# Attention in a hybrid encoder: the large unit's sigmoid in two parts, with a copy of a turned block between them

## The chip, the cores and the metric

The kernel runs on one core of a Trainium2 chip. The metric is the device time of one execution in microseconds. Before the change the median of three runs is 2853.37 us (2853.1 to 2854.35). The core's engines run side by side, each through its own queue in order, and wait for each other by semaphores: PE (matmuls), ACT (activations and copies), DVE (elementwise work and scans), POOL (masks, some elementwise work), and SP, which issues most DMAs.

## The reference

The program is a two-layer encoder over 1024 rows of 1024 columns with 16 meta rows ahead: a gated delta layer with a feed-forward part, a shared projection to keys and values, then a stick-breaking attention layer with its own feed-forward part. The change touches only the attention. For a block of 128 queries and a head of 64 it computes

```python
z = jnp.einsum('bhqd,bhkd->bhqk', q_blk, k) * scale
log_keep = jnp.where(visible, log_beta - z, 0.0)          # log(1 - sigmoid(z))
log_w = log_beta + lax.cumsum(log_keep, axis=3, reverse=True) - log_keep
w = jnp.where(visible, jnp.exp(log_w), 0.0)
return jnp.einsum('bhqk,bhkd->bhqd', w, v)
```

that is, each key's weight is its sigmoid times the product of (1 - sigmoid) over the later visible keys. The kernel takes 1 - sigmoid(z) = sigmoid(-z), forms the running product from the last key backwards, and weighs differences of neighbouring values with it, which gives the same sum.

## The kernel before

The 16 heads are worked through as 8 pairs. A pair has 16 units, one for each head of the two and block of 128 queries, in the order of UNITS: even units are the large ones (blocks 7, 7, 6, 6, 5, 5, 4, 4: 1040, 912, 784 and 656 keys wide), odd units the small ones (blocks 0, 0, 1, 1, 2, 2, 3, 3: 144 to 528 wide). In this text unit u means number u of its pair, and the next pair's unit 0 follows unit 15.

Each unit goes through five steps on four engines:

- scores (L2794, PE): two matmuls for each piece of its keys, cut where a bank of 512 columns of PSUM ends. A unit of 1040 has pieces of 280, 512 and 248; 912 has 512 and 400; 784 has 512 and 272; 656 has 328 and 328. The last matmul raises t_z.
- kept (L1623, ACT): waits for t_z, writes sigmoid(-z/8) of the whole unit from PSUM to SBUF in one instruction, raises t_kp.
- unseen (POOL, L1192): waits for t_kp, sets the unseen keys of the last 128 columns to 1, raises t_km. POOL does this in the order of the units.
- scan (DVE, L2234): waits for t_km, forms the running product from the last column to the first, raises t_p. Also in the order of the units.
- turn (L2829, PE): waits for t_p, transposes the unit's blocks into one of two PSUM banks, up to four blocks at a time, and take_turned (L1631, ACT) copies them to SBUF and raises t_ca. Small units of blocks 0 to 2 and all units with one entry in TURNS need one turn, the others two, block 7 three. A turn waits until the copy of the turn two before it is done, because they share a bank. Below, (u, g) is turn g of unit u.

Then weigh (L2845, PE) multiplies the turned weights with the values, and DVE's outputs (L2302) add the result to the pair's output.

The order is written out by hand. PE's is in slot (L2863): in the slot of unit U it does turn (U, 0), the scores of unit U + 3, turn (U, 1), then, in slots 0, 3, 4, 7, 8 and so on, the weighing of unit U - 1, and turn (U, 2). Scores of unit U wait until the sigmoid of unit U - 2 is done, since they use the same banks. ACT's order (L1670) in a slot is the copy of (U, 0), the sigmoid of U + 3, the further copies of U, in slots 9 to 11 the copy of the next pair's values, and in slot 4 the copy of the last pair's result:

```python
take_turned(unit, 0)
if unit + 3 < PAIRS * NU:
    kept(unit + 3)
for g in range(1, parts):
    take_turned(unit, g)
```

In an odd slot the sigmoid is that of a large unit, in an even slot that of a small one. In the last pair no values are turned, and ACT copies two blocks of the output projection's weights in slots 5 and 7, whose low parts DVE forms behind its scans.

Of the kernel before, what the change touches and what calls it, by code (L numbers as in the profile page):

```python
# [8 lines left out]
ACT = mybir.ActivationFunctionType  # L9
# [20 lines left out]
PAIRS = 8  # L30
# [34 lines left out]
def level_blocks(b):  # L65
# [9 lines left out]
UNITS = [(h, i) for big in (7, 6, 5, 4) for h in range(2) for i in (big, 7 - big)]  # L75
NU = len(UNITS)
TURNS = [[(0, 1)], [(0, 2)], [(0, 3)], [(0, 3), (3, 1)], [(0, 4), (4, 1)], [(0, 4), (4, 2)], [(0, 4), (4, 3)],
         [(0, 3), (3, 3), (6, 2)]]
V_PARTS = [(0, 4), (4, 4), (8, 1)]
V_SLOT = {9: 0, 10: 1, 11: 2}  # L80
# [22 lines left out]
def last_turn(U):  # L103

    return TURN_NO["P", U, len(TURNS[UNITS[U % NU][1]]) - 1]


def z_place(U):

    u = U % NU  # L110
    n = META + 128 * (UNITS[u][1] + 1)
    return {7: 232, 4: 184, 3: 1272}.get(UNITS[u][1], 0 if u % 2 == 0 else 1536), n


X_OF = [0, 4, 1, 2, 5, 3, 6]
# [82 lines left out]
def trunk(nc, x, meta_tokens, gdn_norm_g, gdn_w_in, gdn_conv_w, gdn_a_log, gdn_dt_bias, gdn_onorm_g,  # L198
# [23 lines left out]
    with ctx:  # L222
        def sem(name):
            return ctx.enter_context(nc.semaphore(name))
# [279 lines left out]
        with ExitStack() as a:  # L504
# [6 lines left out]
            NT, Kde, V, U, attn, Qd, Kd = ([None, None] for _ in range(7))  # L511
# [119 lines left out]
        def step_done(p, i):  # L631

            return STEP_NO[p, i] + 1

        t_load = [sem("t_load0"), sem("t_load1")]
        (t_vload, t_hi, t_lo, t_zero, t_z, t_kp, t_km, t_p, t_tr, t_ca, t_pv, t_ot, t_oh, t_ol) = (
            sem(f"t_{n}") for n in "vload hi lo zero z kp km p tr ca pv ot oh ol".split())
        PSf = PS[:, :, :].rearrange("p b n -> p (b n)")

        def keys_of(j):  # L640

            return (KL0, KH0, QS0) if j == 0 else (set_o if j % 2 else set_e)
# [11 lines left out]
        def dV_of(j):  # L654

            return dV12[j % 2] if j else dV0

        def P_of(U):

            return (PB, Psm)[U % 2][U // 2 % 2]  # L660

        def PT_of(U):

            return (PTb, PTs)[U % 2][U // 2 % 2]

        def tail_of(U):

            return 512 if U % 2 else 1024
# [258 lines left out]
        def _(pool):  # L927
# [259 lines left out]
            def unseen(unit):  # L1187

                n = z_place(unit)[1]
                last = P_of(unit)[:, n - 128:n]  # L1190
                pool.wait_ge(t_kp, unit + 1)
                pool.affine_select(out=last, in_=last, compare_op=ALU.is_ge, fill=1.0, base=-1,  # L1192
                                   pattern=[[-1, 128]], channel_multiplier=1).then_inc(t_km, 1)
# [25 lines left out]
        def _(act):  # L1219
            def hi(s, count):  # L1220

                act.wait_ge(raw_in[s], count)
                act.activation(WH[s][:, :], raw[s][:, :], ACT.Copy).then_inc(w_hi, 1)

            def hi_scaled(s, count):

                act.wait_ge(w_gain, count)
                act.activation(WH[s][:, :], raw[s][:, :], ACT.Copy).then_inc(w_hi, 1)
# [378 lines left out]
            def high_part(l):  # L1607

                b, n = l % 2, L if l < 16 else SEQ
                if l // 8 == 1:  # L1610
                    return
                done = TAKEN0[P_KV] + 3 * (l + 1) if l < 16 else TAKEN0[P_Q] + 2 * (l - 15)
                act.wait_ge(taken, done)
                if l > 1:
                    act.wait_ge(stored[b], stored_by(l - 2))
                act.activation(partH[b][:, 0:n], obuf[:, b, 0:n], ACT.Copy).then_inc(t_hi, 1)

            for l in range(23):
                high_part(l)
                if l < 20:  # L1620
                    hi_scaled(6 + l % 4, 32 + l + 5)

            def kept(U):  # L1623

                z0, n = z_place(U)
                act.wait_ge(t_z, U + 1)
                if U > 3:
                    act.wait_ge(t_tr, last_turn(U - 4) + 1)
                act.activation(P_of(U)[:, 0:n], PSf[:, z0:z0 + n], ACT.Sigmoid, scale=-0.125).then_inc(t_kp, 1)

            def take_turned(U, g):  # L1631

                k0, nb = TURNS[UNITS[U % NU][1]][g]
                n = TURN_NO["P", U, g]
                act.wait_ge(t_tr, n + 1)
                if U > 3:
                    act.wait_ge(t_pv, U // 4 * 2 - 1 + U % 2)
                if n == last_turn(U):
                    act.wait_ge(t_zero, 6)
                    act.activation(PT_of(U)[0:META, tail_of(U):tail_of(U) + 32], PS[0:META, 4 + n % 2, 128 * nb + 96:128 * nb + 128], ACT.Copy)  # L1640
                act.activation(PT_of(U)[:, 128 * k0:128 * (k0 + nb)], PS[:, 4 + n % 2, 0:128 * nb], ACT.Copy).then_inc(t_ca, 1)

            def take_values(j, g):

                k0, nb = V_PARTS[g]
                n = TURN_NO["V", j, g]
                rows = META if g == 2 else 128
                act.wait_ge(t_tr, n + 1)
                act.wait_ge(t_zero, 2 if j == 0 else 10)
                if j > 2:  # L1650
                    act.wait_ge(t_pv, NU // 2 * (j - 1))
                act.activation(dV_of(j)[0:rows, k0:k0 + nb, :].rearrange("p k (q c) -> p k q c", c=64)[:, :, 0:4:3, :],
                               PS[0:rows, 4 + n % 2, 0:128 * nb].rearrange("p (k q c) -> p k q c", q=2, c=64),
                               ACT.Copy).then_inc(t_ca, 1)

            def pair_result(j):

                act.wait_ge(t_ot, 4 * (j + 1))
                if j == 5:
                    for b in range(2):  # L1660
                        act.wait_ge(stored[b], stored_by(22 + b))
                act.activation(XH[:, j, META:L], oT[:, :], ACT.Copy).then_inc(t_oh, 1)

            kept(0)
            take_values(0, 0)
            take_values(0, 1)
            kept(1)
            take_values(0, 2)
            kept(2)
            high_part(23)  # L1670
            for unit in range(PAIRS * NU):
                j, u = divmod(unit, NU)
                parts = len(TURNS[UNITS[u][1]])
                take_turned(unit, 0)
                if unit + 3 < PAIRS * NU:
                    kept(unit + 3)
                for g in range(1, parts):
                    take_turned(unit, g)
                if j < PAIRS - 1:
                    if u in V_SLOT:  # L1680
                        take_values(j + 1, V_SLOT[u])
                    if u == 4 and j:
                        pair_result(j - 1)
                elif u == 4:
                    pair_result(j - 1)
                elif u in (5, 7):
                    hi(u // 2 - 2, 16 * (P_O.slot0[u // 2 - 2] + 1))
# [26 lines left out]
        def _(dve):  # L1714
# [514 lines left out]
            def scan(U):  # L2229

                n = z_place(U)[1]
                dve.wait_ge(t_km, U + 1)
                P = P_of(U)[:, 0:n][:, ::-1]
                dve.tensor_tensor_scan(P, P, P, 1.0, ALU.mult, ALU.bypass).then_inc(t_p, 1)  # L2234
# [97 lines left out]
        def _(pe):  # L2332
# [119 lines left out]
            for c in range(NC):  # L2452
                m = pe.matmul(PS[0:C, 6, 16 * c:16 * c + 16], abT[:, c * C:(c + 1) * C], pick[:, :], start=True, stop=True)
# [340 lines left out]
            def scores(U):  # L2794

                j, u = divmod(U, NU)
                h, i = UNITS[u]
                KL, KH, QS = keys_of(j)
                z0, n = z_place(U)
                q = QS[h][:, 128 * i:128 * i + 128]  # L2800
                if u in (0, 2):
                    pe.wait_ge(t_load[u // 2], 96 * (j + 1))
                if U > 1:
                    pe.wait_ge(t_kp, U - 1 if u else U)
                c0 = 0
                while c0 < n:
                    c1 = min(n, c0 + 512 - (z0 + c0) % 512)
                    z = PSf[:, z0 + c0:z0 + c1]
                    pe.matmul(z, q, KL[h][:, c0:c1], start=True, stop=False)
                    m = pe.matmul(z, q, KH[h][:, c0:c1], start=False, stop=True)  # L2810
                    c0 = c1
                m.then_inc(t_z, 1)

            def turn_values(j, g):
# [48 lines left out]
            def slot(U):  # L2863

                j, u = divmod(U, NU)
                parts = len(TURNS[UNITS[u][1]])
                turn(U, 0)
                if U + 3 < PAIRS * NU:
                    scores(U + 3)
                if parts > 1:  # L2870
                    turn(U, 1)
                if U and (U - 1) % 4 > 1:
                    weigh(U - 1)
                if parts > 2:
                    turn(U, 2)
                if u in V_SLOT and j < PAIRS - 1:
                    turn_values(j + 1, V_SLOT[u])
# [116 lines left out]
```

## Time and profile before

| | before |
|---|---|
| median of three runs | 2853.37 us |
| profiled execution, its own time | 2855.62 us |
| its span | 2853.9 us |
| PE busy | 2760.0 us (97%) |
| PE weight loads (PEld) busy | 2503.1 us (88%) |
| DVE busy | 1970.0 us (69%) |
| ACT busy | 1078.1 us (38%) |
| POOL busy | 1223.0 us (43%) |
| first and last sigmoid of the attention start at | 1793.7 and 2073.8 us |

The busy time of PE is of pipelined matmuls with modelled ends: of two in a row the second starts before the first has ended, so that a short wait can hide in it. The weight load of a matmul (PEld) runs ahead of it and shows such a wait more plainly. The page's shares are means over stages that differ; the attention is a tenth of the span.

### The profile page before, as it was taken

The numbers are of one execution on the slowest core, as the hardware profiler recorded it, in microseconds if no ns is written. First come the engines' busy times: TensorE is split into PE (matmuls) and PEld (weight loads), VectorE is DVE, ScalarE is ACT, GpSimd is POOL, SyncE is SP. The second block draws the span as 40 slices with busy tenths as digits, with TensorE's granted clock in tenths as the row PEclk, the third lists the DMA queues.
The fourth block names the chain that finished last, engine by engine and source line by source line (L and its number), as shares of the span: only waits on it lengthen the run. The fifth ranks groups of instructions, "written<-read, shape, count | busy, mean of one in ns | idle before, by whom it ended". The sixth has DMA issues, their size and how long they took to land. (4 is left out here: it accounts for less than half of the span.)

```text
span 2853.9 us, 48644 instructions
## 1 busy us (share of the span) xinstructions
PE 2760.0 (97%) x19450; PEld 2503.1 (88%) x19450; DVE 1970.0 (69%) x2494; ACT 1078.1 (38%) x1938; POOL 1223.0 (43%) x1058
## 2 busy tenths in 40 slices
PE   8999999999999999999999999899999999999998
PEld 7999998888989999999998998788887888887776
DVE  6766536666468777777777444577747988888777
ACT  5222224544444322333434101466734333334333
POOL 3000025554155656655762001233334765664665
PEclk9999999999999999999999999999999999999999
DMA  4333332231302232234432325544310233225432
GB/s 128 91 90 83 90 125 93 94 112 55 88 8 86 97 112 99 93 134 147 150 124 77 140 90 168 156 108 106 83 60 30 96 111 111 96 96 183 152 129 89
DMA packets 215995, 298.40 MB, mean 105 GB/s; under 512 B 9915, under 2 KB 151372, under 8 KB 215772
## 3 DMA queue, kind: packets, MB, share of 16 engines
q1 hardware_dynamic: 205194, 257.01, 28.8%
q0 software_dynamic: 10368, 38.21, 3.9%
q8 instruction: 156, 2.56, 0.4%
q14 instruction: 67, 0.55, 0.1%
q10 hardware_dynamic: 210, 0.07, 0.0%
HBM read 212.08 MB, written 83.19 MB: 103 GB/s over the span
## 5 line engine op out<-in xcount | busy, mean ns | idle before, releaser
L2083 DVE TENSOR_TENSOR RL<-RAW,RH 128x512 fp32r<-128x512 f32 (+1 forms) x408 | 410.8, 1007 | 217.0 <-ACT RH L1497 215.5
L1497 ACT ACTIVATE RH<-RAW 128x512 fp32r<-128x512 f32 (+1 forms) x408 | 249.0, 617 | 691.2 <-POOL RAW L1123 265.7
L2759 PE MATMUL PS<-QP,RH 128*128 128x512 f32 x1584 | 495.9, 394 | 0.0
L2762 PE MATMUL PS<-QP,RH 128*128 128x260 f32 x1584 | 416.5, 284 | 0.0
L2761 PE MATMUL PS<-QP,RH 128*128 128x260 f32 x1584 | 416.3, 284 | 0.0
L2759 PEld LDWEIGHTS PS<-QP,RH 128*128 128x128 f32 x1584 | 299.6, 189 | 67.8
L2759 PE MATMUL PS<-QP,RL 128*128 128x512 f32 x792 | 313.4, 396 | 16.6 <-DVE QP L2144 13.0
L2761 PEld LDWEIGHTS PS<-QP,RH 128*128 128x128 f32 x1584 | 301.5, 190 | 0.0
L2762 PEld LDWEIGHTS PS<-QP,RH 128*128 128x128 f32 x1584 | 301.0, 190 | 0.0
L1123 POOL TENSOR_TENSOR RAW<-RAW 128x512 f32<-128x512 f32 (+1 forms) x136 | 208.2, 1531 | 152.3 <-DVE RL L2083 147.0
L2340 PE MATMUL PS<-YH,WL 128*128 128x348 f32 (+1 forms) x744 | 241.6, 325 | 2.9 <-DVE WL L1718 2.9
L2342 PE MATMUL PS<-YH,WH 128*128 128x348 f32 (+1 forms) x744 | 239.9, 322 | 0.0
L2341 PE MATMUL PS<-YL,WH 128*128 128x348 f32 (+1 forms) x744 | 239.5, 322 | 0.0
L2761 PE MATMUL PS<-QP,RL 128*128 128x260 f32 x792 | 225.8, 285 | 13.8 <-DVE QP L2144 5.3
L2762 PE MATMUL PS<-QP,RL 128*128 128x260 f32 x792 | 225.1, 284 | 0.0
L2759 PEld LDWEIGHTS PS<-QP,RL 128*128 128x128 f32 x792 | 149.8, 189 | 54.0 <-issue 17.8
L988 POOL DMA_DIRECT2D s_in<-obuf x32 | 30.8, 961 | 332.0 <-ACT obuf L1282 332.0
L1123 POOL TENSOR_TENSOR RAW<-TS,RAW 128x512 f32<-128x512 f32 (+1 forms) x68 | 93.2, 1371 | 185.1 <-DVE RL L2083 184.7
L2117 DVE TENSOR_TENSOR sg<-PS,sg 128x520 f32<-128x520 f32 (+1 forms) x240 | 161.2, 684 | 8.7 <-POOL ua L1136 6.4
L2761 PEld LDWEIGHTS PS<-QP,RL 128*128 128x128 f32 x792 | 150.9, 191 | 15.9 <-issue 10.7
L2117 DVE TENSOR_TENSOR ua<-PS,ua 128x520 f32<-128x520 f32 (+1 forms) x240 | 160.7, 683 | 3.7 <-PE PS L2759 3.6
L2234 DVE TENSOR_TENSOR_SCAN PB<-PB 128x1040 f32<-128x1040 f32 (+3 forms) x64 | 123.1, 1924 | 47.3 <-POOL PB L1192 46.2
(375 smaller groups left out, 6987.4 us busy)
## 6 DMA issues: line engine op xcount, KB each, us to landing
RAW<-in_ffn_w_gate_up SPq DMA_DIRECT2D x44, 1024.0 KB, 5.2
s_in<-obuf POOLq DMA_DIRECT2D x32, 520.0 KB, 4.4
raw<-in_gdn_w_in SPq DMA_DIRECT2D x32, 512.0 KB, 4.1
RAW<-in_ffn_w_down SPq DMA_DIRECT2D x16, 1024.0 KB, 5.5
QF<-s_a SPq DMA_DIRECT2D x12, 1040.0 KB, 8.1
QF<-s_a SPq DMA_DIRECT2D x12, 1024.0 KB, 6.5
s_a<-ua SPq DMA_DIRECT2D x22, 520.0 KB, 2.8
s_a<-ua SPq DMA_DIRECT2D x22, 512.0 KB, 3.2
```

The costliest lines, as they stand in the source:

```text
L988: pool.dma_start(s_in_w[t:t + 1].rearrange("t p c j -> p (t c) j"), obuf[:, j % 2, :].rearrange("p (c j) -> p c j", j=C)).then_inc(stored[ ...
L1123: pool.tensor_tensor(out, a, b, op).then_inc(m.f_sum[0], 1)
L1497: act.activation(m.RH[n % m.ring][:, 0:kn, :], m.weight_block(p, i), ACT.Copy).then_inc(m.f_hi[0], 1)
L2083: dve.tensor_tensor(m.RL[n % m.ring][:, 0:kn, :], m.weight_block(p, i), m.RH[n % m.ring][:, 0:kn, :].bitcast(F32), ALU.subtract).then_inc( ...
L2117: dve.tensor_tensor(m.parts(m.out_block(p, w)), z, m.parts(m.out_block(p, r)), ALU.add).then_inc(m.f_d[0], 1)
L2234: dve.tensor_tensor_scan(P, P, P, 1.0, ALU.mult, ALU.bypass).then_inc(t_p, 1)
L2340: pe.matmul(PS[:, bank, 0:n], wl, xh, start=(k == 0), stop=False)
L2341: pe.matmul(PS[:, bank, 0:n], wh, xl, start=False, stop=False)
L2342: m = pe.matmul(PS[:, bank, 0:n], wh, xh, start=False, stop=(k == KT - 1))
L2759: done = pe.matmul(acc, w, x, start=first, stop=last)
L2761: pe.matmul(acc[:, 0, :], w, x[:, 0, :], start=first, stop=last)
L2762: done = pe.matmul(acc[:, 1, :], w, x[:, 1, :], start=first, stop=last)
```

## The change

PE's order of work stays as it is, and so do POOL's and DVE's. The scores of an even (large) unit raise one more semaphore, t_za, with the last matmul of the piece before the last. The sigmoid of a large unit becomes two instructions: kept_first, which waits for t_za and takes all pieces but the last, and kept, which waits for t_z, takes the last piece and raises t_kp. Small units keep one.

ACT's order in an odd slot becomes: the copy of (U, 0), the first part of the sigmoid of U + 3, the further copies of U (units 13 and 15 have one), the copy of (U + 1, 0) where taken_early says so, and then the last part of the sigmoid. taken_early holds for units 2, 4, 6 and 8 of a pair, and in the last pair for 10 and 12 too. In an even slot the copy of (U, 0) is left out where it was taken early, and the copy of (U, 1) now stands ahead of the small unit's sigmoid.

```diff
+def z_pieces(U):
+    z0, n = z_place(U)
+    edges = [0] + [e - z0 for e in range(0, 4096, 512) if z0 < e < z0 + n] + [n]
+    return list(zip(edges, edges[1:]))
...
+            def kept_first(U):
+
+                z0, c1 = z_place(U)[0], z_pieces(U)[-1][0]
+                act.wait_ge(t_za, U // 2 + 1)
+                if U > 3:
+                    act.wait_ge(t_tr, last_turn(U - 4) + 1)
+                act.activation(P_of(U)[:, 0:c1], PSf[:, z0:z0 + c1], ACT.Sigmoid, scale=-0.125)
+
             def kept(U):
 
                 z0, n = z_place(U)
+                c0 = 0 if U % 2 else z_pieces(U)[-1][0]
                 act.wait_ge(t_z, U + 1)
-                if U > 3:
+                if U % 2 and U > 3:
                     act.wait_ge(t_tr, last_turn(U - 4) + 1)
-                act.activation(P_of(U)[:, 0:n], PSf[:, z0:z0 + n], ACT.Sigmoid, scale=-0.125).then_inc(t_kp, 1)
+                act.activation(P_of(U)[:, c0:n], PSf[:, z0 + c0:z0 + n], ACT.Sigmoid, scale=-0.125).then_inc(t_kp, 1)
...
+            def taken_early(U):
+
+                j, u = divmod(U - 1, NU)
+                return 0 < U < PAIRS * NU and U % 2 == 0 and len(TURNS[UNITS[u][1]]) == 1 and (u not in V_SLOT or j == PAIRS - 1)
...
-                take_turned(unit, 0)
-                if unit + 3 < PAIRS * NU:
-                    kept(unit + 3)
-                for g in range(1, parts):
-                    take_turned(unit, g)
+                ahead_one = unit + 3 < PAIRS * NU
+                if unit % 2:
+                    take_turned(unit, 0)
+                    if ahead_one:
+                        kept_first(unit + 3)
+                    for g in range(1, parts):
+                        take_turned(unit, g)
+                    if taken_early(unit + 1):
+                        take_turned(unit + 1, 0)
+                    if ahead_one:
+                        kept(unit + 3)
+                else:
+                    if not taken_early(unit):
+                        take_turned(unit, 0)
+                    take_turned(unit, 1)
+                    if ahead_one:
+                        kept(unit + 3)
+                    for g in range(2, parts):
+                        take_turned(unit, g)
...
+                    if U % 2 == 0 and k == len(pieces) - 2:
+                        m.then_inc(t_za, 1)
                 m.then_inc(t_z, 1)
```

## Rows read from the trace of the kernel before

**Rows 1.** Busy time by engine, one steady pair: us, busy and instructions, clock, DMA
```profile
1899.95:1933.50 33.55, 31.96 (x331) 27.86 (x330) 24.70 (x21) 23.43 (x64) 10.86 (x16) 1.00 0.49 112
```

**Rows 2.** Waits, 1830 to 2060 us: us in total, times, longest
```profile
PEld PS L2840 <- ACT PTb L1641: 15.1, 34, 0.7
```

**Rows 3.** Timeline of PEld, one steady pair: start, us, idle before, releaser
```profile
1902.50 0.31 PEld L2840 LDWEIGHTS PS<-ident,PS 128*128 128x128 f32 x3 [0.32 <-ACT PTb L1641]
...
1910.33 0.14 PEld L2840 LDWEIGHTS PS<-ident,PB 128*128 128x128 f32 x1 [0.66 <-ACT PTs L1641]
...
1910.81 0.31 PEld L2840 LDWEIGHTS PS<-ident,PS 128*128 128x128 f32 x3 [0.28 <-ACT PTb L1641]
...
1918.91 0.20 PEld L2840 LDWEIGHTS PS<-ident,PB 128*128 128x128 f32 x2 [0.73 <-ACT PTb L1641]
...
1919.59 0.14 PEld L2840 LDWEIGHTS PS<-ident,PS 128*128 128x128 f32 x1 [0.36 <-ACT PTb L1641]
...
1927.30 0.20 PEld L2840 LDWEIGHTS PS<-ident,PS 128*128 128x128 f32 x2 [0.53 <-ACT PTb L1641]
```

**Rows 4.** Timeline of PE, same pair
```profile
1920.79 1.97 PE L2856 MATMUL PS<-PTb,dV 128*64 128x128 f32 x32
...
1922.77 0.66 PE L2840 MATMUL PS<-ident,PB 128*128 128x128 f32 x4
...
1925.61 0.60 PE L2840 MATMUL PS<-ident,PB 128*128 128x128 f32 x4
...
1930.25 0.66 PE L2840 MATMUL PS<-ident,PB 128*128 128x128 f32 x4
...
1933.74 0.60 PE L2840 MATMUL PS<-ident,PB 128*128 128x128 f32 x4
```

**Rows 5.** Timeline of ACT, same pair
```profile
1909.02 1.04 ACT L1629 ACTIVATE PB<-PS 128x1040 f32<-128x1040 f32 x1 [0.47 <-PE PS L2810]
...
1918.38 0.48 ACT L1641 ACTIVATE PTb<-PS 128x384 f32<-128x384 f32 x1
...
1920.89 0.93 ACT L1629 ACTIVATE PB<-PS 128x912 f32<-128x912 f32 x1 [0.49 <-PE PS L2810]
1923.47 0.60 ACT L1641 ACTIVATE PTb<-PS 128x512 f32<-128x512 f32 x1 [1.64 <-PE PS L2840]
1923.96 0.39 ACT L1629 ACTIVATE PS<-PS 128x272 f32<-128x272 f32 x1
```

**Rows 6.** ACT's groups by shape, 1833 to 2067 us: busy, mean ns, idle before
```profile
L1629 ACT ACTIVATE PB<-PS 128x784 f32<-128x784 f32 x14 | 11.4, 813 | 1.2 <-PE PS L2810 1.2
...
L1629 ACT ACTIVATE PS<-PS 128x400 f32<-128x400 f32 x14 | 6.8, 488 | 0.0
```

**Rows 7.** Timeline of POOL, same pair
```profile
1921.97 0.29 POOL L1192 TENSOR_SCALAR_AFFINE_SELECT PB<-PB 128x128 f32<-128x128 f32 x1 [0.88 <-ACT PB L1629]
```

**Rows 8.** Timeline of DVE, same pair
```profile
1922.29 2.06 DVE L2234 TENSOR_TENSOR_SCAN PB<-PB 128x912 f32<-128x912 f32 x1 [0.44 <-POOL PB L1192]
...
1930.27 1.79 DVE L2234 TENSOR_TENSOR_SCAN PB<-PB 128x784 f32<-128x784 f32 x1
```

**Rows 9.** Timeline of DVE, first pair
```profile
1813.64 2.32 DVE L2234 TENSOR_TENSOR_SCAN PB<-PB 128x1040 f32<-128x1040 f32 x1 [1.96 <-POOL PB L1192]
```

**Rows 10.** Timeline of PE, first pair
```profile
1795.33 0.37 PE L2825 MATMUL PS<-ident,dvT 128*16 128x128 f32 x1 [2.79 <-ACT dVp L1652]
...
1816.11 0.52 PE L2840 MATMUL PS<-ident,PB 128*128 128x128 f32 x3 [1.05 <-DVE PB L2234]
```

**Rows 11.** Timeline of PE, last pair
```profile
2062.46 0.44 PE L2840 MATMUL PS<-ident,PS 128*128 128x128 f32 x2 [1.24 <-ACT PTb L1641]
```

**Rows 12.** Busy time by engine in stretches around two gaps of PE (columns as in Rows 1)
```profile
1796.00:1801.40 5.40, 5.35 (x13) 4.20 (x14) 1.96 (x2) 0.00 (x1) 1.59 (x1) 0.50 0.09 35
...
1811.10:1813.20 2.10, 0.53 (x5) 0.28 (x4) 0.58 (x1) 2.10 (x4) 1.22 (x5) 1.00 1.04 317
1813.20:1818.00 4.80, 3.58 (x21) 2.49 (x22) 3.30 (x3) 3.60 (x12) 4.25 (x10) 1.00 0.97 271
```

More of the change, by code:

```diff
@@ L635, in trunk @@
         t_load = [sem("t_load0"), sem("t_load1")]
+        t_za = sem("t_za")
         (t_vload, t_hi, t_lo, t_zero, t_z, t_kp, t_km, t_p, t_tr, t_ca, t_pv, t_ot, t_oh, t_ol) = (
@@ L1662, in pair_result @@
                 act.activation(XH[:, j, META:L], oT[:, :], ACT.Copy).then_inc(t_oh, 1)
+            def taken_early(U):
+                j, u = divmod(U - 1, NU)
+                return 0 < U < PAIRS * NU and U % 2 == 0 and len(TURNS[UNITS[u][1]]) == 1 and (u not in V_SLOT or j == PAIRS - 1)
+            kept_first(0)
             kept(0)
@@ L1668, in _ @@
             take_values(0, 2)
+            kept_first(2)
             kept(2)
@@ L2804, in scores @@
                     pe.wait_ge(t_kp, U - 1 if u else U)
-                c0 = 0
-                while c0 < n:
-                    c1 = min(n, c0 + 512 - (z0 + c0) % 512)
+                pieces = z_pieces(U)
+                for k, (c0, c1) in enumerate(pieces):
                     z = PSf[:, z0 + c0:z0 + c1]
@@ L2810, in scores @@
                     m = pe.matmul(z, q, KH[h][:, c0:c1], start=False, stop=True)
-                    c0 = c1
+                    if U % 2 == 0 and k == len(pieces) - 2:
+                        m.then_inc(t_za, 1)
                 m.then_inc(t_z, 1)
```

## The prediction, made before the result was known

> **What bounds the kernel now.** I first read the busy time by stretch. The attention lasts from about 1790 to 2080 us, and the six pairs from the second to the seventh repeat to a hundredth: 33.55 us each, PE busy 31.96, DVE 24.70, ACT 23.43, POOL 10.86 [rows 1]. PE is the bound, and a microsecond on it is a microsecond of the kernel, since the mill behind it is PE's too. The list of waits then says what PE waits for inside a pair: ACT's copies of turned blocks, and nothing else of size [rows 2]. PEld's timeline places these waits (the loads run ahead of the matmuls and show a wait whole): 0.32 us ahead of turn (11,0), 0.66 and 0.28 ahead of (14,1) and (15,0), 0.73 and 0.36 ahead of (2,2) and (3,0), 0.53 ahead of (7,0) [rows 3]. Together 2.88 us a pair, some 20 us in all: that is what any change of ACT's order can win. Last, the timelines of PE, ACT, POOL and DVE around each place, because ACT's order also decides when a sigmoid is done, and from there the way is mask, scan, turn. No scan bounds PE in these six pairs: that of unit 6 ends at 1924.35 and its turn starts at 1925.61 [rows 4, 8]. A scan's end reaches PE 0.15 us later (1813.64 + 2.32 to 1816.11, where PE does wait for one) [rows 9, 10], so unit 6 has 1.11 us to spare.
>
> **The change part by part.** I follow PE's shift, pair by pair; minus is earlier. Durations: an ACT instruction's successor starts about 0.1 us before it ends (1923.47 + 0.60 against 1923.96) [rows 5]; of the new shapes, 792 columns are taken as 0.82 us from the row of 784 (0.813), 400 and 272 as the small sigmoids of those widths, 0.49 [rows 6] and 0.39 [rows 5]; a split so costs ACT some 0.05 us more in all, bounded by 0 and 0.1 (the overlap).
>
> *Slots 13 to 15 (no early copy; the second turned block of 13 and 15 goes between the parts).* The sigmoid of the next unit 0 started at 1909.02, after 0.47 idle for its scores [rows 5]. Its first 792 columns are ready a last piece earlier: start 1908.79, the copy of (13,1) at 1909.51 to 1909.84, in place of 1910.28. PE's (14,1) moves from 1910.34 to 1909.90. But ACT then has the 248 columns at 1909.75 and the copy of (14,0) at 1910.01, only 0.18 sooner, and (15,0) waits for that one: 1910.66 in place of 1910.82. Shift -0.16. Bounds: 0 (ACT gains nothing) and -0.94 (both waits of rows 3 go). I keep -0.16, since ACT's queue there is full.
>
> *Slots 1 and 2 (early copy of unit 2).* No weighing lies between scores 4 and turn (2,0), so PE is ready in time. The 512 columns end, then the copy of (2,0) runs 0.67 us sooner than at 1918.38 [rows 5] seen against PE's own stream, and (2,2) all but loses its wait. The 400 columns and the copy (2,1) follow, and (3,0) now waits for (2,1) some 0.4 us. Waits of 0.94 beyond PE's normal hand-over become 0.54: shift -0.40, bounds 0 and -1.09. Unit 4's sigmoid ends 0.1 to 0.3 us later; its scan had over 1.5 us to spare.
>
> *Slot 3 (early copy of unit 4): the loss.* Behind scores 6, PE weighs unit 2, 1920.79 to 1922.77, and only then turns (4,0) [rows 4]. ACT takes the 512 columns at about 1920.5, in place of the whole 912 at 1920.89, and then stands at the copy of (4,0), which waited until 1923.47 before too [rows 5]; there, however, the sigmoid was done. The 400 columns are queued behind it, and behind those POOL's mask 6 and DVE's scan 6. From the start T of turn (4,0): turns 0.66, hand-over 0.04, copy 0.49 to the next start, 400 columns 0.49, makes T + 1.68; to the mask 0.14 and the mask 0.29 [rows 7]; 0.03; scan 2.06 [rows 8]; to PE 0.15: T + 4.35. PE is there at T + 2.84 (1925.61 less 1922.77) [rows 4]. Shift +1.51. Bounds: +1.2 (the mask already waiting, shorter hand-overs) and +1.8 (the mask falls into scan 5).
>
> *Slots 5 and 6 (early copy of unit 6).* PE turns it right behind scores 8, so the copy of (6,0) follows at once and (7,0) loses its 0.53 but for the usual hand-over: -0.42, bounds 0 and -0.53. Unit 8's scan becomes late too, but weighing 6 (28 matmuls) is ahead of its turn: just in time, bounds 0 and +0.3.
>
> *Slot 7 (early copy of unit 8).* Weighings 6 and, in the next slot, 7 stand around it as in slot 3; the second part has 272 columns: T + 1.58, mask and scan of 1.79 [rows 8], T + 3.98. PE is at turn (10,0) at T + 3.49 (1933.74 less 1930.25) [rows 4]: +0.49. Of the waits behind it (0.56 with the values' turns, 0.32 of it ahead of (11,0) [rows 3]) about 0.24 stays, also because (10,1) is now copied ahead of unit 13's sigmoid. Together +0.17, bounds -0.3 and +0.6.
>
> *At nothing:* the increment on t_za; the split in slots 9 and 11, where nothing stands between the parts (unit 12's and 14's scans have over 2 us to spare); the small sigmoids moved behind the second copy in even slots, hidden by the slack of the odd units' scans, from 1.7 us; without it, up to 0.5 us each.
>
> Sum of one pair: -0.16 - 0.40 + 1.51 - 0.42 + 0.17 = +0.70; six pairs +4.2. **First pair:** its turns of units 2 to 6 wait for scans anyway (1.05 us at unit 2 [rows 10]), which POOL's stores and memsets hold, so the late part of unit 6 costs it less; I estimate +0.7, bounds 0 and +1.5. **Last pair:** no values are turned, so units 10 and 12 are taken early too and PE reaches turn (10,0) 0.43 us sooner in its stream. -0.40 and +1.51 as before; unit 7's wait of 1.24 [rows 11], there because a weight copy on ACT came first, goes (-1.4); but the same weight copy now delays (6,1), its low part delays scan 11, and scans 10, 14 and 15 come late: 0.5 + 0.93 + 0.75 + 0.45. Estimate +2.3, bounds 0 and +4. All together **+7.2 us**. The profiled execution has 2855.62 us (span 2853.9, 1.72 around it): 2862.8. The median of the runs, 2853.37, is 2.25 below it, so the median should be **2860.6**.
>
> **Rivals.** *A, gain and loss cancel (no change).* The waits of slots 13 to 15 and 1 to 3 go nearly whole, -1.3 in place of -0.56, and the pair nets to zero: with what the first and the last pair leave, about 2855. For it: 2.03 us of waits lie there [rows 3]. Against: each copy gained is followed at once by another on a full ACT.
> *B, faster.* The spare time of the scans covers the late second part: then slots 3 and 7 cost nothing and -0.98 a pair remains, seven times, 2846.5. It decides at 1.11 us of delay of scan 6 against its turn. Against: weighing 2 alone is 1.98 us long [rows 4], and PE and ACT keep their order.
> *C, TensorE's clock falls at the new gap.* After PE stood 2.79 us up to 1795.33 [rows 10] its clock was granted at 0.50 (1.2 of 2.4 GHz) for 5.40 us, which loses 2.7 us [rows 12]; eight times, 2882. Against: between 1811.1 and 1813.2 PE was busy 0.53 of 2.10 us, and the clock stayed at 1.00, there and behind it [rows 12]; the new gaps are about as short. The Trainium skill (TensorE: Matmul & The Clock Gate, "Part 1: The HAM clock gate") says that idleness makes the gate halve the clock; read for any gap, that rule makes C the forecast; the first of these rows agrees with it, the other two don't.
>
> **How the numbers follow.** The forecast has 62 in 100, A 24, B 8, C 6. A measurement of this kernel tells 0.2% from no change, 5.7 us, so the border is at 2859.1, below the forecast by 1.5: of its 62, 52 count as slower and 10 as same. With C slower 58, with A same 34, faster 8. Taking the nearer bounds of the terms gives 2856 to 2866 for the forecast; the range takes in A to 2852.5 and ends at 2867, leaving out B and C.
>
> **What would show it.** In the profile after: PE waits for DVE's scan of 912 columns, some 1.5 us, ahead of unit 6's turn in every pair, and for that of 784 ahead of unit 10's, 0.5; ACT's second part of 400 columns starts behind a copy of 512; the PEld waits ahead of (7,0) and (2,2) are gone; a pair lasts 34.2 to 34.3. It is wrong if no scan shows as a releaser of PE, if a pair is under 33.55, or if the granted clock falls under 1.0 in the attention's middle.

## The result, and the profile after

The changed kernel takes 2863.64 us (median of six runs, 2861.35 to 2865.75); the kernel before, timed beside it, 2854.72 (six runs, 2853.1 to 2858.29). The ratio is 1.0031 with a 95% interval of 1.0021 to 1.0041: slower by 8.9 us. The forecast was slower by 7.2, at 2860.6, in a range that holds the time.

The page of the kernel after (its span, and busy time with shares and instructions by engine). ACT has 64 instructions more, one for each large unit. PE's busy time grew by 1.8 us, the span by 8.8: PE stands longer.

```profile
span 2862.7 us, 48708 instructions
...
PE 2761.8 (96%) x19450; PEld 2504.4 (87%) x19450; DVE 1969.1 (69%) x2494; ACT 1080.6 (38%) x2002; POOL 1241.5 (43%) x1058
```

From the start of unit 2's scores to the last group of matmuls of the last weighing the attention took 270.48 us before (1809.66 to 2080.14) and 277.95 after (1809.13 to 2087.08): +7.5. In front of it the kernel is 0.5 us shorter and behind it 1.9 longer, in code that the change leaves alone; the last section comes back to the latter. One steady pair, busy time by engine with the columns of [rows 1]: 34.30 us in place of 33.55, at the same granted clock of 1.00.

```profile
1912.45:1946.75 34.30, 32.00 (x329) 27.84 (x329) 24.58 (x22) 23.81 (x75) 13.20 (x16) 1.00 0.49 109
```

The waits of the kernel after between 1830 and 2060 us, as in [rows 2] (total, times, longest). There one entry of size was PE's, PEld for ACT's copies. Now the second line here is new: PE waits for a scan of a large unit, 13 times, up to 1.4 us.

```profile
PEld PS L2878 <- ACT PTs L1658: 10.9, 13, 1.6
PE PS L2878 <- DVE PB L2272: 10.5, 13, 1.4
PEld PS L2878 <- ACT PTb L1658: 10.0, 28, 0.5
```

PEld's timeline in that pair, kernel after, places them as [rows 3] did: the wait ahead of (14,1) fell from 0.66 to 0.22, that of (15,0) grew from 0.28 to 0.53, (2,2) fell from 0.73 to 0.24, (3,0) grew from 0.36 to 0.47, and ahead of (6,0) stands 1.55. The releaser named there is a copy that had long been done; PE's own timeline below names the scan.

```profile
1911.77 0.14 PEld L2878 LDWEIGHTS PS<-ident,PB 128*128 128x128 f32 x1 [0.22 <-ACT PTs L1658]
...
1912.51 0.31 PEld L2878 LDWEIGHTS PS<-ident,PS 128*128 128x128 f32 x3 [0.53 <-ACT PTb L1658]
...
1920.11 0.20 PEld L2878 LDWEIGHTS PS<-ident,PB 128*128 128x128 f32 x2 [0.24 <-ACT PTb L1658]
...
1920.88 0.14 PEld L2878 LDWEIGHTS PS<-ident,PS 128*128 128x128 f32 x1 [0.47 <-ACT PTb L1658]
...
1928.40 0.42 PEld L2878 LDWEIGHTS PS<-ident,PB 128*128 128x128 f32 x4 [1.55 <-ACT PTs L1658]
```

PE's timeline, kernel after, answers to [rows 4]: weighing of unit 2, then turns (4,0), (6,0), (7,0), (8,0), (10,0). (6,0) starts 4.35 us behind (4,0), where it was 2.84; (10,0) starts 3.98 behind (8,0), where it was 3.49.

```profile
1922.09 1.97 PE L2894 MATMUL PS<-PTb,dV 128*64 128x128 f32 x32
...
1924.08 0.66 PE L2878 MATMUL PS<-ident,PB 128*128 128x128 f32 x4
...
1928.43 0.63 PE L2878 MATMUL PS<-ident,PB 128*128 128x128 f32 x4 [1.36 <-DVE PB L2272]
...
1929.75 0.44 PE L2878 MATMUL PS<-ident,PS 128*128 128x128 f32 x2
...
1932.70 0.66 PE L2878 MATMUL PS<-ident,PB 128*128 128x128 f32 x4
...
1936.68 0.63 PE L2878 MATMUL PS<-ident,PB 128*128 128x128 f32 x4 [0.33 <-DVE PB L2272]
```

The chain behind the first of these, on ACT, POOL and DVE of the kernel after (their timelines). ACT ends the first 512 columns of unit 6 at 1922.43 and has the second part's scores by then, but the copy of (4,0) is ahead in its queue and waits 2.34 us for PE's turn, which waits for the weighing. So the 400 columns start at 1925.26, the mask at 1925.90, the scan at 1926.23; it ends at 1928.29 and PE starts at 1928.43.

```profile
1921.83 0.60 ACT L1637 ACTIVATE PB<-PS 128x512 f32<-128x512 f32 x1
1924.77 0.60 ACT L1658 ACTIVATE PTb<-PS 128x512 f32<-128x512 f32 x1 [2.34 <-PE PS L2878]
1925.26 0.50 ACT L1646 ACTIVATE PB<-PS 128x400 f32<-128x400 f32 x1
```

```profile
1925.90 0.29 POOL L1200 TENSOR_SCALAR_AFFINE_SELECT PB<-PB 128x128 f32<-128x128 f32 x1 [2.84 <-ACT PB L1646]
1926.61 1.77 POOL L1200 TENSOR_SCALAR_AFFINE_SELECT PS<-PS 128x128 f32<-128x128 f32 x1 [0.41 <-ACT PS L1646]
```

```profile
1926.23 2.06 DVE L2272 TENSOR_TENSOR_SCAN PB<-PB 128x912 f32<-128x912 f32 x1 [2.41 <-POOL PB L1200]
```

### The profile page after: what moved, and what is told of

It reads as the page before. It is cut to its first block and busy times, and to the rows that moved or that the text cites. A ratio compares the mean times of both kernels' runs of the same rounds, so it can differ in the third digit from the quotient of the medians.

```text
span 2862.7 us, 48708 instructions
## 1 busy us (share of the span) xinstructions
PE 2761.8 (96%) x19450; PEld 2504.4 (87%) x19450; DVE 1969.1 (69%) x2494; ACT 1080.6 (38%) x2002; POOL 1241.5 (43%) x1058
```

## The experiments

The theory was that the whole loss is the early copy of units 4 and 8: ACT stands at a copy that can't start, with the rest of a sigmoid queued behind it, and PE then waits for the scan. Its rival was that the loss comes from the other parts too (two instructions for one, the small sigmoid placed later), so that the change loses without early copies. A second question was where the forecast's gains lie, since they had been credited to the early copies of units 2 and 6. Each kernel was timed in 4 to 11 executions beside the kernel before, whose median is 2854.69 us in the first set (the first four kernels below) and 2855.3 in the second. All windows below have the columns of [rows 1].

**Early copies of units 2 and 6 alone** (and of 10 in the last pair).

```diff
-                return 0 < U < PAIRS * NU and U % 2 == 0 and len(TURNS[UNITS[u][1]]) == 1 and (u not in V_SLOT or j == PAIRS - 1)
+                return 0 < U < PAIRS * NU and U % 4 == 2 and len(TURNS[UNITS[u][1]]) == 1 and (u not in V_SLOT or j == PAIRS - 1)
```

> Early copies only for units 2 and 6 of a pair (and 10 in the last), where PE turns the unit right behind the scores; units 4 and 8 (and 12) are copied in their own slot, with nothing between the two parts of the sigmoid. Theory (the loss is the second part queued behind the copies of units 4 and 8, which PE reaches only after a weighing; the other moves gain): no wait of PE for a scan in the steady pairs, the waits ahead of (2,2) and (7,0) stay small, a pair takes 33.55 - 0.16 - 0.40 - 0.42 - 0.32 = 32.25 us, the whole about 9 us under the kernel before (2846 against its 2855). Rival (every early copy and the split cost ACT what they win, and the loss is spread over them): a pair of 33.9 or more, the whole within 4 us of the changed kernel's 2863 or half way between the two.

Measured: 2850.82 us, ratio 0.9985 (0.9976 to 0.9993), and a pair of 32.63.

```profile
1907.87:1940.50 32.63, 31.72 (x329) 27.81 (x329) 24.51 (x22) 23.72 (x75) 9.72 (x16) 1.00 0.51 114
```

No turn waits for a scan, and (6,0) follows (4,0) by 2.84 us as before: the loss is that of the early copies of 4 and 8, and the rival (33.9 or more) falls. The theory's gains were too large, though: the pair is 0.38 longer than it asked for, and the whole 3.9 us under the kernel before, not 9. PEld's timeline of this kernel shows where the 0.38 is: (7,0) still waits.

```profile
1923.99 0.20 PEld L2878 LDWEIGHTS PS<-ident,PS 128*128 128x128 f32 x2 [0.52 <-ACT PTb L1658]
```

On ACT's timeline the copy (6,0), the second line below, waits for no engine and runs only at 1923.37: ACT works without a gap from 1920.87 on, the pair's 1024-column result copy (the first line) among that work. In the kernel after PE stood 1.36 us ahead of (6,0), and ACT had done all of it and stood 0.86 us at the copy (6,0).

```profile
1921.61 1.04 ACT L1679 ACTIVATE XH<-oT 128x1024 fp32r<-128x1024 f32 x1
...
1923.37 0.57 ACT L1658 ACTIVATE PTb<-PS 128x512 f32<-128x512 f32 x1
```

**Early copies of units 4 and 8 alone** (and of 12 in the last pair).

```diff
-                return 0 < U < PAIRS * NU and U % 2 == 0 and len(TURNS[UNITS[u][1]]) == 1 and (u not in V_SLOT or j == PAIRS - 1)
+                return 0 < U < PAIRS * NU and U % 4 == 0 and len(TURNS[UNITS[u][1]]) == 1 and (u not in V_SLOT or j == PAIRS - 1)
```

> Early copies only for units 4 and 8 (and 12 in the last pair). Theory: both waits of PE for a scan stay, 1.4 to 1.5 us ahead of unit 6's turn and 0.3 to 0.5 ahead of unit 10's; the gain ahead of (7,0) goes (0.4 back), that ahead of (2,2) stays by the split alone: a pair of 34.4 to 34.8 us, the whole 9 to 13 us over the kernel before. Rival (loss spread over all four): a pair of about 33.9.

Measured: 2861.31 us, ratio 1.0019 (1.001 to 1.0028), pair 34.09. Below the expectation: without the early copies of 2 and 6 it should have been longer than the kernel after, and it is 0.2 shorter. The scan's wait is there unchanged, first the window, then the wait list of this kernel over its steady pairs. Two stretches tell more. From (2,0) to (3,0) it takes 1.65 us, less than the 1.85 with the early copy of unit 2. From (6,0) to (7,0), in the last fence, it takes 1.31, as short as in the kernel after, although unit 6 isn't copied early.

```profile
1910.58:1944.67 34.09, 31.83 (x329) 27.84 (x329) 24.55 (x21) 23.77 (x75) 12.86 (x16) 1.00 0.49 112
```

```profile
PE PS L2878 <- DVE PB L2272: 10.2, 12, 1.4
```

```profile
1926.37 0.63 PE L2878 MATMUL PS<-ident,PB 128*128 128x128 f32 x4 [1.36 <-DVE PB L2272]
...
1927.68 0.44 PE L2878 MATMUL PS<-ident,PS 128*128 128x128 f32 x2
```

**No early copy at all**: the sigmoid in two parts, and the order of the even slots, stay.

```diff
-                return 0 < U < PAIRS * NU and U % 2 == 0 and len(TURNS[UNITS[u][1]]) == 1 and (u not in V_SLOT or j == PAIRS - 1)
+                return U < 0 and len(TURNS[UNITS[u][1]]) == 1 and (u not in V_SLOT or j == PAIRS - 1)
```

> No early copy at all: the sigmoid of a large unit in two parts, the second turned block of units 13 and 15 between them, and in even slots the second copy ahead of the small sigmoid. Theory: no wait for a scan; shifts of -0.16 (slots 13 to 15), -0.60 (units 2 and 3), 0 ahead of (7,0), -0.3 (slots 9 to 11): a pair of 32.5 us, the whole about 7 us under the kernel before. Rival (the split costs ACT more than its 0.05 us and delays the copies): a pair at or over 33.55, the whole not under the kernel before.

Measured: 2849.72 us, ratio 0.9981 (0.9972 to 0.9989), pair 32.72. The rival falls: the change without early copies is faster than before, by 0.83 a pair. The pair is 0.2 over the expected 32.5, since (7,0), put at no change, waits 0.80, longer than the 0.53 of [rows 3]. The window, then PEld's line:

```profile
1911.31:1944.03 32.72, 31.58 (x329) 27.82 (x329) 24.59 (x21) 23.74 (x75) 9.77 (x16) 1.00 0.51 113
```

```profile
1927.53 0.20 PEld L2878 LDWEIGHTS PS<-ident,PS 128*128 128x128 f32 x2 [0.80 <-ACT PTb L1658]
```

**The small sigmoid ahead of the second copy again**, all else as in the kernel after.

```diff
-                    take_turned(unit, 1)
                     if ahead_one:
                         kept(unit + 3)
+                    take_turned(unit, 1)
```

> The changed kernel, but in even slots the small unit's sigmoid stands ahead of the second copy again, as in the kernel before. Theory: the second copies of units 2 and 10 come 0.3 to 0.5 us later and PE waits for them ahead of (3,0) and (11,0): a pair of 34.6 to 35.0 us, the whole 3 to 5 us over the changed kernel. Rival (that order was hidden and is worth nothing): a pair of 34.3, the same time as the changed kernel.

Measured: 2866.8 us, ratio 1.0041 (1.0028 to 1.0053), pair 34.87, inside the expectation. The moved small sigmoid is worth 0.57 a pair; with the old place (3,0) waits 0.76 and (11,0) 0.35 again.

```profile
1911.53:1946.40 34.87, 32.05 (x329) 27.84 (x329) 24.60 (x22) 23.66 (x74) 12.23 (x16) 1.00 0.49 108
```

**Turns (4,0) and (8,0) ahead of the weighing in PE's order**, so that ACT's early copy would find its turn done.

```diff
-                turn(U, 0)
+                if u not in (4, 8):
+                    turn(U, 0)
...
+                if u in (3, 7):
+                    turn(U + 1, 0)
                 weigh(U - 1)
```

> The changed kernel, but PE turns units 4 and 8 ahead of the weighing of the slot before, right behind the scores. Theory (two locks: PE's order, and under it the buffer: the copy of (4,0) writes where unit 0's turned weights lie, which that very weighing reads, and its wait on t_pv holds it until the weighing is done): the copy still starts only at the weighing's end, the wait for scan 6 shrinks by little, from 1.55 to about 1.3 us, a pair takes 34.0 to 34.3 us. Rival (PE's order alone is what makes the second part late): the copy of (4,0) starts about 2 us sooner, the wait for scan 6 is gone, a pair takes under 33 us and the whole is under the kernel before.

Measured: 2883.13 us, ratio 1.0092 (1.0078 to 1.0106), pair 36.87: a miss, and on the other side. PE's timeline of this kernel shows why: turn (4,0), the first line, now waits itself for its scan, the weighing (two lines) is queued behind it, and turn (6,0) still waits 1.24.

```profile
1929.97 0.63 PE L2878 MATMUL PS<-ident,PB 128*128 128x128 f32 x4 [0.98 <-DVE PB L2272]
1930.53 1.97 PE L2894 MATMUL PS<-PTb,dV 128*64 128x128 f32 x32
1932.33 0.26 PE L2897 MATMUL PS<-PTb,dV 128*64 128x32 f32 x4
...
1936.35 0.63 PE L2878 MATMUL PS<-ident,PB 128*128 128x128 f32 x4 [1.24 <-DVE PB L2272]
```

From (3,0) to (6,0) this costs 1.08 us more than in the kernel after, from (7,0) to (10,0), the same way, 1.50. ACT's copy of (4,0) did not come sooner. It starts at 1932.69, 2.09 us behind the end of its turn (1929.97 + 0.63) and just when the weighing has ended, and the releaser is the weighing's last line, not the turn:

```profile
1932.69 0.60 ACT L1658 ACTIVATE PTb<-PS 128x512 f32<-128x512 f32 x1 [3.43 <-PE PS L2897]
```

take_turned waits for this weighing too (its wait on t_pv): the weighing reads the turned weights of units 0 and 2, and the copy of unit 4 writes the buffer of unit 0. So the early copy was locked twice, by PE's order and by its target buffer; moving the turn opens only the first lock.

**Early copy of unit 6 alone.**

```diff
-                return 0 < U < PAIRS * NU and U % 2 == 0 and len(TURNS[UNITS[u][1]]) == 1 and (u not in V_SLOT or j == PAIRS - 1)
+                return U < PAIRS * NU and U % NU == 6
```

> The split everywhere, an early copy of unit 6 alone. Theory (early copies pay only where PE turns the unit right behind the scores and a wait for that copy follows: unit 6 by 0.28 us a pair, that of unit 2 costs 0.28, from the two pair lengths 32.63 with both and 32.72 with none): a pair of 32.4 us, the whole 2849 or a little under. Rival (the two early copies don't add up): 32.6 to 32.9.

Measured: 2847.06 us, ratio 0.9968 (0.9956 to 0.998), pair 32.46 as expected. This beats both kernels: 8.2 us under the one before.

```profile
1906.53:1938.99 32.46, 31.60 (x329) 27.81 (x329) 24.54 (x21) 23.68 (x75) 9.64 (x16) 1.00 0.52 116
```

PE's timeline of this kernel, turns (2,0), (3,0), (6,0) and (7,0); their distances are 1.64 and 1.68:

```profile
1913.13 0.49 PE L2878 MATMUL PS<-ident,PB 128*128 128x128 f32 x3
...
1914.77 0.33 PE L2878 MATMUL PS<-ident,PS 128*128 128x128 f32 x1
...
1920.80 0.60 PE L2878 MATMUL PS<-ident,PB 128*128 128x128 f32 x4
...
1922.48 0.44 PE L2878 MATMUL PS<-ident,PS 128*128 128x128 f32 x2 [0.28 <-ACT PTb L1658]
```

**Early copies of units 6 and 14.**

```diff
-                return 0 < U < PAIRS * NU and U % 2 == 0 and len(TURNS[UNITS[u][1]]) == 1 and (u not in V_SLOT or j == PAIRS - 1)
+                return U < PAIRS * NU and U % NU in (6, 14)
```

> As the kernel with unit 6 alone, and unit 14 early too: in slot 13 the copy of (14,0) stands ahead of the last 248 columns. Theory: PE's wait of 0.53 us ahead of (15,0), which is for that copy, shrinks by 0.25, and unit 0's scan, 0.5 us later, still has time: a pair of 32.2 us, the fastest of all. Rival: scan 0 comes late for its turn and the pair is 32.5 or more.

Measured: 2848.28 us, ratio 0.9968 (0.9955 to 0.998), pair 32.35. The wait ahead of (15,0) fell from 0.53 to 0.28 as expected, but only 0.11 of it reaches the pair. Part of the rest is what the rival named: scan 0 now ends at 1909.87, and turn (0,0) starts 0.14 behind it, so it waits for that scan. The time can't be told from that of the kernel with unit 6 alone.

```profile
1907.54:1939.89 32.35, 31.72 (x331) 27.77 (x330) 24.51 (x21) 23.66 (x73) 10.32 (x16) 1.00 0.53 115
```

**The kernel before with only the even slots' new order**: no second part, no early copy.

```diff
                 take_turned(unit, 0)
+                if unit % 2 == 0:
+                    take_turned(unit, 1)
                 if unit + 3 < PAIRS * NU:
                     kept(unit + 3)
-                for g in range(1, parts):
+                for g in range(2 if unit % 2 == 0 else 1, parts):
                     take_turned(unit, g)
```

> The kernel before with one part of the change alone: in even slots the second copy stands ahead of the small unit's sigmoid; no sigmoid is split, no copy is early. Theory: the waits ahead of (3,0) and (11,0) go (0.36 and 0.32), the others stay: a pair of 32.9 to 33.1 us, the whole about 4 us under the kernel before; the split alone is then worth the 0.2 to 0.4 that are left to 32.72. Rival (the gain is the split's): 33.4 to 33.6.

Measured: 2854.61 us, ratio 0.9996 (0.9987 to 1.0005), not to be told from before by its time, where about 4 us were expected; the pair tells it, 33.27 in place of 33.55, over the expected 32.9 to 33.1. Its attention, measured as above, takes 268.39 us, 2.1 less than before, but in its profile unit 2's scores start 1.8 later: up to there the ten kernels' profiles differ by up to 5.5 us.

```profile
1911.46:1944.73 33.27, 31.67 (x331) 27.81 (x330) 24.59 (x22) 23.69 (x65) 9.02 (x16) 1.00 0.51 114
```

The waits ahead of (3,0) and (11,0) are gone, and (7,0), in PEld's timeline of this kernel, waits longer than the 0.53 of [rows 3]:

```profile
1928.13 0.20 PEld L2842 LDWEIGHTS PS<-ident,PS 128*128 128x128 f32 x2 [0.75 <-ACT PTb L1641]
```

The cause lies in slot 4. Before, the small sigmoid of unit 7 followed the copy (4,0) at once [rows 5] while PE still turned (4,1). Now the copies of (4,1) stand there and wait for that turn, which ends at 1924.74; they start at 1924.78, in the second line below. From copy (4,0) to copy (6,0), the last line, this kernel's ACT takes 3.42 us; the kernel before took 3.21, from 1923.47 [rows 5] to the copy (6,0) in the second fence.

```profile
1924.09 0.60 ACT L1641 ACTIVATE PTb<-PS 128x512 f32<-128x512 f32 x1 [1.64 <-PE PS L2842]
1924.78 0.19 ACT L1640 ACTIVATE PTb<-PS 16x32 f32<-16x32 f32 x1
...
1927.51 0.57 ACT L1641 ACTIVATE PTb<-PS 128x512 f32<-128x512 f32 x1
```

```profile
1926.68 0.57 ACT L1641 ACTIVATE PTb<-PS 128x512 f32<-128x512 f32 x1
```

**The ledger.** The distance from one turn's start to another's on PE, in one steady pair of each kernel (us), and the pair. Between columns one part of the change is added, so that each difference is what that part adds to those before it.

| stretch | before | + even order | + two parts | + early 6 | + early 2 | + early 4 and 8 (after) | forecast for after, less before | measured |
|---|---|---|---|---|---|---|---|---|
| (13,0) to (15,0) | 3.34 | 3.34 | 3.16 | 3.16 | 3.16 | 3.15 | -0.16 | -0.19 |
| (2,0) to (3,0) | 2.24 | 1.95 | 1.64 | 1.64 | 1.85 | 1.85 | -0.40 | -0.39 |
| (4,0) to (6,0) | 2.84 | 2.83 | 2.84 | 2.84 | 2.84 | 4.35 | +1.51 | +1.51 |
| (6,0) to (7,0) | 1.69 | 1.91 | 1.95 | 1.68 | 1.67 | 1.32 | -0.42 | -0.37 |
| (8,0) to (10,0) | 3.49 | 3.49 | 3.49 | 3.49 | 3.49 | 3.98 | +0.49 | +0.49 |
| (10,0) to (13,0) | 7.30 | 7.09 | 6.97 | 6.97 | 6.97 | 6.97 | -0.32 | -0.33 |
| the pair | 33.55 | 33.27 | 32.72 | 32.46 | 32.63 | 34.30 | +0.70 | +0.75 |

By parts: the even slots' order -0.28, the two parts -0.55, the early copy of unit 6 -0.26, that of unit 2 +0.17, those of 4 and 8 +1.67. The parts don't simply add up: put onto the two parts alone, the copies of 4 and 8 cost 1.37 (34.09 less 32.72), and taken out of the kernel after, the even slots' order is worth 0.57.

## Why the prediction was right, and where its reasons were not

*The bound.* Right: the pair is PE's, and PE's waits are the whole account. The differences of the six stretches sum to +0.72 of the pair's +0.75. Of the signs named all came but one: the wait ahead of (2,2) shrank to 0.24 and did not go.

*Slot 3, the loss.* Right in place, releaser and size: T + 4.35 was forecast and measured, step by step, and the kernel without early copies of 4 and 8 shows no such wait. What the prediction did not know is the second lock, the buffer. It changes nothing in the sum here, since the weighing ends just ahead of the turn, but it is why the obvious repair failed.

*Slot 7.* Right: T + 3.98, and -0.32 behind it. Measured it is -0.33: the even slots' order (-0.21), which is the reason given, and the two parts (-0.12), which were put at nothing in slots 9 and 11.

*Slots 13 to 15.* Right: -0.19 for -0.16, and as forecast most of (14,1)'s gain comes back ahead of (15,0), because ACT's queue is full there.

*Slots 1 and 2.* The sum was right, the step that gave it wrong. The prediction credited -0.40 to the early copy of unit 2. The ledger credits -0.29 to the even order and -0.31 to the two parts, and the early copy gives 0.21 back: with it (2,2) waits 0.24 in place of 0.43 (the line below, PEld in the kernel with unit 6 alone), but (3,0), which waited for nothing in the kernels without it, now waits 0.47, since the second part of the sigmoid follows copy (2,0) and holds back (2,1). The forecast had that wait (0.4) and did not ask whether it was more than the gain.

```profile
1914.39 0.20 PEld L2878 LDWEIGHTS PS<-ident,PB 128*128 128x128 f32 x2 [0.43 <-ACT PTb L1658]
```

*Slots 5 and 6.* The same: a fair sum, a wrong step. The prediction credited -0.42 to the early copy of unit 6. The kernel with early copies of 4 and 8 alone has the stretch as short without that copy. In both, (7,0) waits for nothing because PE stood 1.36 us ahead of (6,0), and ACT meanwhile did its other work. Take that wait away, with early copies of 2 and 6 alone, and 0.52 of the 0.53 is back: the stretch is 1.67, and was 1.69 before. So the -0.37 is a rebate on the loss of slot 3, no gain by itself. The early copy of unit 6 is worth 0.26 where there is no such wait, but there the even order had cost 0.22 first, which the prediction had put at nothing.

*At nothing.* The small sigmoids behind the second copy cost no scan anything, as forecast, but they are not neutral: -0.29, -0.21 and +0.22 at three places, and 0.57 a pair when the old place is put back into the kernel after.

*First and last pair.* From scores 2 to turn (15,0) of the first pair +0.71 (0.7 forecast), the six pairs from there +4.51 (4.2), from turn (15,0) of the seventh pair to the end +2.25 (2.3). In the last pair (2,0) to (3,0) is -0.39 (-0.40 forecast), (4,0) to (6,0) +1.52 (+1.51), unit 7's wait of 1.24 [rows 11] is gone and the stretch to it -1.32 (-1.4), (7,0) to (8,0) +0.48 (0.5) and (8,0) to (10,0) +0.92 (0.93). The rest was right in its sum alone: 0.75 and 0.45 were forecast, 1.20 in all, with scans 14 and 15 named as late; measured is +1.04, of which 0.60 lies ahead of (11,0), where PE waits for a copy of ACT, 0.44 ahead of (14,0), where it waits for the scan, and next to nothing ahead of (15,0).

*The rivals.* A asked for -1.3 in slots 13 to 15 and 1 to 3; the kernel after has -0.58 there, and the most that any kernel here has is -1.0 (units 6 and 14 early). A falls. B named the right point of decision, 1.11 us of delay: scan 6 ends 4.21 us behind the start of turn (4,0) (1928.29 less 1924.08), against 1.58 before (1924.35 less 1922.77): a delay of 2.63, and what goes beyond 1.11 is the 1.52 that PE lost. C fell: the pair's granted clock is 1.00 with its gap of 1.36 us.

*The median.* It is 3.0 us above the forecast. Of that, 1.35 is the kernel before, whose median in six runs is 2854.72 and not 2853.37; 0.3 is the attention (7.5 for 7.2); and 1.3 is what lies around the attention, which the forecast put at zero.

## What to carry to other kernels

Cutting a producer in two lets its consumer's queue breathe only if whatever is put between the halves can start at once: before placing an instruction between them, list all that it waits for (the producer's place in its engine's order, and the last reader of the buffer it writes), and price the chain behind the second half. A ready turn is needed and not enough: of the four early copies two stand behind a weighing and cost 1.67 a pair, and of the two whose turn is ready that of unit 6 wins 0.26 and that of unit 2 loses 0.17, since it holds back the next copy. With unit 6 alone the kernel takes 2847.06 us in place of 2863.64, and 2849.72 is reached without any early copy. And where several edits share a queue, add them one at a time and read one distance per stretch; a correct total can be made of wrong credits.

## What the runs showed of the hardware that was not expected

A mask of 128 columns takes POOL 0.29 us, but one that starts inside a scan of DVE lasts until the scan is over: the one of 1926.61 ends at 1928.38, the scan of 1926.23 at 1928.29, and DVE's next scan, which follows that mask, starts at 1928.41. This is why POOL's busy time in a pair rose from 10.86 to 13.20 us in the kernel after and fell to 9.64 in the one with unit 6 alone. The Trainium skill (SBUF — State Buffer, "Who interferes with whom") says that a VectorE instruction with two SBUF inputs contends with a GpSimd instruction that reads SBUF, and calls the ports that they share an exclusive lock. These two rows agree: the kernel gives the scan its unit as both inputs. No wait of PE for the scan of a small unit shows in these pairs, and nearly all the masks caught are those of small units, so what it cost PE, if anything, is not seen.

Of the 1.9 us behind the attention 1.6 lie in one stretch of the feed-forward part. There PE waits 2.2 us in both kernels and then does the same work (PE rows of after, then of before). Up to the last matmuls shown that takes 5.35 us after (2198.86 to 2204.21) and 3.75 before (2191.89 to 2195.64). In the kernel after the clock was granted at 0.50 for 3.2 us of it; in the kernel before it stayed at 1.00 (windows of after, then of before). So behind a like wait the clock fell in one execution and not in the other, while in the attention the gaps of 1.36 us left it at 1.00.

```profile
2198.86 0.47 PE L2797 MATMUL PS<-QP,RL 128*128 128x512 f32 x1 [2.24 <-DVE QP L2138]
...
2204.21 0.62 PE L2797 MATMUL PS<-QP,RH 128*128 128x512 f32 x2
```

```profile
2191.89 0.47 PE L2759 MATMUL PS<-QP,RL 128*128 128x512 f32 x1 [2.23 <-DVE QP L2100]
...
2195.64 0.62 PE L2759 MATMUL PS<-QP,RH 128*128 128x512 f32 x2
```

```profile
2200.20:2203.40 3.20, 3.20 (x9) 2.44 (x8) 3.11 (x3) 0.00 (x0) 0.00 (x0) 0.50 0.49 154
```

```profile
2191.80:2196.00 4.20, 4.11 (x18) 3.43 (x19) 4.20 (x5) 1.40 (x3) 0.00 (x0) 1.00 0.26 78
```

From the last weighing's last group to the end of the span the kernel before takes 773.8 us, the kernel after 775.6, the other kernels 774.1 to 775.8, with no relation to their edits that could be seen; what decides whether the clock falls was not tried.
